# Input loading and the first norm as one stage of a two-block transformer kernel

## The chip, the cores and the metric

The kernel runs on one core of one Trainium2 chip. The metric is the device time of one execution in microseconds. Before the change three runs took 2965.21, 2969.78 and 2978.34 us; the median is 2969.78 us. A separate execution was taken with the hardware profiler, and all views come from it.

## The reference, cut to what matters

The reference runs a first block of two layers and a second block of two layers with a mixture of experts. The changed part is the very start of the first block: the RMS norm of the input rows (512 tokens of 1024 values, 32-bit floats), and the angles of the rotary embedding, which later stages use.

```python
def rmsnorm(x, g):
    xf = x.astype(jnp.float32)
    y = xf * lax.rsqrt(jnp.mean(xf * xf, axis=-1, keepdims=True) + EPS)
    return (y * g.astype(jnp.float32)).astype(x.dtype)

def rope(x, positions, theta):
    r = x.shape[-1]
    half = r // 2
    inv = jnp.power(jnp.float32(theta), -jnp.arange(half, dtype=jnp.float32) * (2.0 / r))
    ang = positions.astype(jnp.float32)[..., None] * inv
    ...
    c, s = jnp.cos(ang), jnp.sin(ang)

def first_block(x, p, positions, norm_g, ...):
    h = x
    for i in range(DEPTH):          # DEPTH = 2
        hn = rmsnorm(h, norm_g[i])
        if i % 2 == 0:
            m = even_layer(hn, i, positions, ...)   # begins with z = h @ w_in
        ...
```

## The kernel before, in words

The rows of hidden values lie in `g.h` with 128 tokens on the partitions: slot 0 is for 16 meta tokens, which the second block needs, slots 1 to 4 hold the 512 tokens, 1024 values each. `g.hT` is the transposed copy, with the 1024 features on the partitions in eight groups (KD = 8); matmuls read it. Weights come through a ring of four slots. `plan` numbers the chunks of weights, and `feed` issues the DMAs of the chunks up to a number on the SyncE queue, waiting before each until the earlier chunk of its slot has been used (line 192).

A stage is one `nc.Block()`: it gives each engine a program of its own, and at its end all engines wait for each other. Inside a stage the order is that of the code on each engine, tied by semaphores; nothing else plans it. A `Signal` counts up a semaphore and keeps a base from stage to stage, so that the same name can be used again.

`stage_load` is the first stage. SyncE issues five loads in this order: positions, constants (963 KB), all rows of `x` in one transfer (2048 KB), the gains of all norms, and the meta tokens, which wait until GpSimd has zeroed slot 0. All five count up one semaphore, and then `feed(sp, 3)` issues the first three weight chunks of the even layer. VectorE waits for all five (line 231), turns the positions into floats and works out the angles of 40 frequencies for four tiles of tokens: seven operations for the sine and seven for the cosine, each waiting for the one ahead of it (lines 242 to 254). ScalarE applies Sin to both results (line 260).

`stage_norm` is the second stage, called with the four tiles of `x`. ScalarE squares and sums rows 0 and 2 of the four (line 314), VectorE rows 1 and 3 (line 335). GpSimd works out each row's inverse root in two steps, a scale and add (line 276) and a power (line 280), in row order. ScalarE scales a row by its root (line 326) into one of two buffers, so that the third row waits until the first has been transposed. TensorE transposes a row in eight pieces of 128 columns into two of four PSUM banks (line 366), and VectorE moves the two banks to `g.hT` with the gain multiplied in (line 344); the third row's transposes wait until the first row's banks are moved.

The next stage, `stage_even_in`, issues small loads on SyncE (from line 595 on), multiplies the first weight chunk with `g.hT` on TensorE (line 374, four products of 512 columns, 64 matmuls), and reads the results with ScalarE (lines 623 and 625) after an exponential that depends on the small loads. Its products go round six PSUM banks.

Much later, each mixture-of-experts layer makes an `ExpertWeights`, whose loads have a semaphore for each buffer (lines 2323 and 2324); the change gives these other names.

Of the kernel before, what the change touches and what calls it, by code (L numbers as in the profile page):

```python
# [9 lines left out]
ALU = mybir.AluOpType  # L10
ACT = mybir.ActivationFunctionType
AX = mybir.AxisListType

P = 128
D = 1024
KD = D // P
SEQ, META = 512, 16
# [3 lines left out]
TILES = [(0, META)] + [(META + P * i, P) for i in range(SEQ // P)]  # L21
NT = [(P * i, P) for i in range(4)] + [(SEQ, TOKENS - SEQ)]
XT = [1, 2, 3, 4]
# [56 lines left out]
class Signal:  # L80


    def __init__(self, sem):
        self.sem, self.base, self.count = sem, 0, 0
# [114 lines left out]
    return ap1d.rearrange("(a n) -> a n", a=1).to_broadcast([P, n])  # L199


def stage_load(g):

    nc, a = g.nc, g.a
    loaded, angled, sined, chain, zeroed = g.sig("inputs_loaded", "angles_ready", "sines_ready", "vector_step", "padding_zeroed")
    g.sin = g.small[:, 0:160].rearrange("p (t f) -> p t f", t=4)
    g.cos = g.small[:, 160:320].rearrange("p (t f) -> p t f", t=4)
    mark = g.top
    pos_i = g.take(4).bitcast(I32)
    pos = g.take(4)  # L210
    ang, turns, red = g.take(4, 40), g.take(2, 160), g.take(2, 160)
    with nc.Block() as block:
        @block.sync
        def _(sp):
            sp.dma_start(pos_i, a["positions"].rearrange("b (t p) -> p (b t)", p=P), allow_slow_non_contiguous=True).then_inc(*loaded.up(16))
            sp.dma_start(g.const[:, :], a["constants"][:, 0:g.const_at["pool"][0]]).then_inc(*loaded.up(16))
            sp.dma_start(g.h[:, 1:5, :], a["x"].rearrange("b (t p) d -> p (b t) d", p=P)).then_inc(*loaded.up(16))
            sp.dma_start(g.gains[:, :], a["norm_gains"]).then_inc(*loaded.up(16))
            sp.wait_ge(*zeroed.at(1))
            sp.dma_start(g.h[0:META, 0, :], a["meta_tokens_2"]).then_inc(*loaded.up(16))  # L220
            g.feed(sp, 3)
            sp.wait_ge(*loaded.at(80))

        @block.gpsimd
        def _(pool):
            nc.gpsimd.memset(g.h[:, 0, :], 0.0).then_inc(*zeroed.up())
            nc.gpsimd.memset(g.small[:, 512:1024], 0.0).then_inc(*zeroed.up())

        @block.vector
        def _(dve):  # L230
            dve.wait_ge(*loaded.at(80))
            nc.vector.tensor_copy(pos, pos_i).then_inc(*chain.up())
            dve.wait_ge(*chain.last())
            nc.vector.tensor_tensor(ang, pos.unsqueeze(2).to_broadcast([P, 4, 40]), g.c("freq").unsqueeze(1).to_broadcast([P, 4, 40]), ALU.mult).then_inc(*chain.up())
            dve.wait_ge(*chain.last())
            flat = ang.rearrange("p t f -> p (t f)")
            magic = 1.5 * 2.0 ** 23
            c1 = 6.28125
            c2 = float(np.float32(TWO_PI - c1))
            c3 = float(TWO_PI - c1 - c2)  # L240
            for n, quarter in enumerate((0.0, 0.25)):
                nc.vector.tensor_scalar(turns[:, n, :], flat, 1 / TWO_PI, quarter, ALU.mult, ALU.add).then_inc(*chain.up())
                dve.wait_ge(*chain.last())
                nc.vector.tensor_scalar(turns[:, n, :], turns[:, n, :], magic, magic, ALU.add, ALU.subtract).then_inc(*chain.up())
                dve.wait_ge(*chain.last())
                nc.vector.scalar_tensor_tensor(red[:, n, :], turns[:, n, :], -c1, flat, ALU.mult, ALU.add).then_inc(*chain.up())
                dve.wait_ge(*chain.last())
                nc.vector.scalar_tensor_tensor(red[:, n, :], turns[:, n, :], -c2, red[:, n, :], ALU.mult, ALU.add).then_inc(*chain.up())
                dve.wait_ge(*chain.last())
                nc.vector.scalar_tensor_tensor(red[:, n, :], turns[:, n, :], -c3, red[:, n, :], ALU.mult, ALU.add).then_inc(*chain.up())  # L250
                dve.wait_ge(*chain.last())
                nc.vector.tensor_scalar(red[:, n, :], red[:, n, :], quarter * TWO_PI, 3.1415925, ALU.add, ALU.min).then_inc(*chain.up())
                dve.wait_ge(*chain.last())
                nc.vector.tensor_scalar(red[:, n, :], red[:, n, :], -3.1415925, None, ALU.max).then_inc(*angled.up())

        @block.scalar
        def _(act):
            for n, dst in enumerate((g.sin, g.cos)):
                act.wait_ge(*angled.at(n + 1))
                nc.scalar.activation(dst.rearrange("p t f -> p (t f)"), red[:, n, :], ACT.Sin).then_inc(*sined.up())  # L260
            act.wait_ge(*sined.at(2))
    g.top = mark


# [9 lines left out]
def inverse_root(g, pool, out, sums, scale, chain, done, times=None):  # L274

    g.nc.gpsimd.tensor_scalar(out, sums, scale, EPS, ALU.mult, ALU.add).then_inc(*chain.up())  # L276
    pool.wait_ge(*chain.last())
    power = g.c("power")[0:out.shape[0], 0:1].to_broadcast(list(out.shape))
    if times is None:
        g.nc.gpsimd.tensor_tensor(out, out, power, ALU.pow).then_inc(*done.up())  # L280
    else:
        g.nc.gpsimd.tensor_tensor(out, out, power, ALU.pow).then_inc(*chain.up())
        pool.wait_ge(*chain.last())
        g.nc.gpsimd.tensor_scalar(out, out, times, None, ALU.mult).then_inc(*done.up())
# [661 lines left out]
def plan_odd(g):  # L946
    w = g.a["od_w_in"][0]
    chunks = [g.plan(w[:, 0:448], KD, 448), g.plan(w[:, 2496:2504], KD, 8)]
    chunks += [g.plan(w[:, 960 + 512 * n:1472 + 512 * n], KD, 512) for n in range(3)]
    chunks += [g.plan(w[:, 448:960], KD, 512), g.plan(w[:, 2504:3016], KD, 512)]  # L950
    up = [g.plan(g.a["od_w_uq"][0], 2, HC * DQK), g.plan(g.a["od_w_ukv"][0], 1, 1024)]
    out = [g.plan(g.a["od_w_out"][0][:, 512 * n:512 * n + 512], KD, 512) for n in range(2)]
    return chunks, up, out
# [518 lines left out]
def stage_delta(g, ring_upto):  # L1472
# [45 lines left out]
    with nc.Block() as block:  # L1518
# [250 lines left out]
        def _(pool):  # L1769
# [21 lines left out]

            build(0)
            build(1)
            nc.gpsimd.memset(lo[0:64, :, :], 0.0).then_inc(*zeroed.up())
            build(2)
# [521 lines left out]
class ExpertWeights:  # L2317


    def __init__(self, g, layer):  # L2320
        self.up = [g.ring[:, 0:2, :].rearrange("p a (k n) -> p (a k) n", k=4), g.take(KD, D), g.take(KD, D)]
        self.down = [ap.rearrange("p (k n) -> p k n", k=4) for ap in (g.ring[:, 2, :], g.ring[:, 3, :])]
        self.up_in = [g.sig(f"up_loaded_{n}", f"up_second_loaded_{n}") for n in range(3)]
        self.down_in = g.sig("down_loaded_0", "down_loaded_1")
        self.wu, self.wd = g.a["moe_w_up_2"][layer], g.a["moe_w_down_2"][layer]

    def load_up(self, sp, e, n, half):
# [1233 lines left out]
def plan_first_half(g):  # L3561

    a = g.a
    even = [g.plan(a["ev_w_in"][0][:, 0:512], KD, 512)] + [g.plan(a["ev_w_in"][0][:, 512 + 384 * n:896 + 384 * n], KD, 384) for n in range(8)]
    even_out = [g.plan(a["ev_w_out"][0][:, 512 * n:512 * n + 512], KD, 512) for n in range(2)]
    return even, even_out


def plan_ple(g, layer):
    proj = g.plan(g.a["ple_w_proj"][layer], 2, D)  # L3570
    return [g.plan(g.a["ple_w_gate"][layer][:, 512 * n:512 * n + 512], KD, 512) for n in range(2)], proj


def build(nc, a, const_at):
    with ExitStack() as ctx:
        g = Program(nc, ctx, a, const_at)
        plans = {}
        plans["even"] = plan_first_half(g)
        plans["ple0"] = plan_ple(g, 0)
        plans["odd"] = plan_odd(g)  # L3580
        plans["ple1"] = plan_ple(g, 1)
        plans["fox"] = plan_fox(g)
        plans["hg"] = plan_hg(g)
        stage_load(g)
        even, even_out = plans["even"]
        stage_norm(g, XT, g.gain(0), even[3])
        stage_even_in(g, even, even_out[0] + 2)
        stage_even_attention(g, even_out[0] + 4)
        stage_out(g, XT, even_out, even_out[1] + 4)
        g.top = 0  # L3590
        gate, proj = plans["ple0"]
        stage_norm(g, XT, None, g.fed)
        stage_ple(g, 0, gate, proj, gate[1] + 4)
        odd_layer(g, plans["odd"])
        gate, proj = plans["ple1"]
        stage_norm(g, XT, None, g.fed)
        stage_ple(g, 1, gate, proj, gate[1] + 4)
        fox_layer(g, plans["fox"])
        moe_layer(g, 0, plans["hg"][0]["f", 1] + 1)
        hg_layer(g, plans["hg"])  # L3600
        moe_layer(g, 1, g.fed)
# [37 lines left out]
```

## Time and profile before

| what | value |
|---|---|
| median of three runs | 2969.78 us |
| time of the profiled execution | 2970.92 us |
| its span | 2969.1 us |
| mean granted TensorE clock | 0.93 |
| TensorE matmul busy | 2640.1 us (89%) |
| VectorE busy | 781.6 us (26%) |
| ScalarE busy | 536.3 us (18%) |
| GpSimd busy | 488.4 us (16%) |
| bytes moved by DMA | 532.34 MB, mean 179 GB/s |

The span is the time from the first to the last instruction of the profiled execution. Shares are averages over a long program whose stages have different limits, so the first stages are read from their own stretch: the timeline lists what each engine did and what ended its idle time, and the stretches give busy times, the granted clock of TensorE (1.00 is 2.4 GHz, 0.50 is 1.2 GHz) and what DMA moved.

### The profile page before, as it was taken

Reading aid. Unit: us, or ns where it says so; the run is one execution under the profiler, and the core shown is the slowest. Engines: PE = TensorE matmul, PEld = TensorE weight load, DVE = VectorE, ACT = ScalarE, POOL = GpSimd, SP = SyncE. Lnnn points to the kernel's source line nnn. Section 1 sums busy time; section 2 is a strip of 40 time slices with the busy share of each in tenths; the row PEclk is TensorE's granted clock in tenths of the full one; section 3 lists DMA queues with packets and bytes.
Section 4 is the critical chain, followed back from the end, with each engine's and each line's share of the span. In section 5 each row is a group of like instructions: output and inputs, shape, how many; then the busy total and the mean of one; then the engine's idle time right before and its main releaser. Section 6 shows DMA issues by size and latency. Waiting matters only on the chain. (4 is left out here: it accounts for less than half of the span.)

```text
span 2969.1 us, 37794 instructions
## 1 busy us (share of the span) xinstructions
PE 2640.1 (89%) x15472; PEld 1434.4 (48%) x15472; DVE 781.6 (26%) x1719; ACT 536.3 (18%) x1269; POOL 488.4 (16%) x710
## 2 busy tenths in 40 slices
PE   6997898989868999999699999959999879999994
PEld 3654445445564445466455555524445444544441
DVE  2305211333331032151411111120346341211112
ACT  2105101322230021250100001011244210100000
POOL 1526101034210122170000000020234100000001
PEclk9997898997969999998799999979999789999997
DMA  4221003101001041011699999963010059999996
GB/s 168 65 77 43 29 32 105 49 10 71 31 3 37 13 153 67 27 47 55 233 409 411 411 411 411 411 245 117 2 58 30 29 229 385 411 411 411 411 411 246
DMA packets 180226, 532.34 MB, mean 179 GB/s; under 512 B 21312, under 2 KB 31424, under 8 KB 180096
## 3 DMA queue, kind: packets, MB, share of 16 engines
q1 hardware_dynamic: 167488, 505.22, 44.0%
q10 hardware_dynamic: 10240, 16.79, 1.6%
q0 software_dynamic: 2368, 8.52, 0.8%
q8 instruction: 92, 1.51, 0.2%
q14 instruction: 38, 0.31, 0.0%
HBM read 507.26 MB, written 23.10 MB: 179 GB/s over the span
## 5 line engine op out<-in xcount | busy, mean ns | idle before, releaser
L374 PE MATMUL psum<-weight_ring,hidden_T 128*128 128x512 f32 (+3 forms) x1664 | 658.3, 553 | 15.1 <-DMA arena<-in_p_T 11.4
L374 PEld LDWEIGHTS psum<-weight_ring,hidden_T 128*128 128x128 f32 x1664 | 314.9, 195 | 333.7 <-issue 258.5
L2694 PE MATMUL psum<-hidden_T,arena 128*128 128x128 f32 x2304 | 287.9, 281 | 21.5 <-DVE hidden_T L2689 21.5
L2694 PEld LDWEIGHTS psum<-hidden_T,arena 128*128 128x128 f32 x2304 | 271.0, 194 | 70.7 <-issue 48.7
L2705 PE MATMUL psum<-arena,hidden_T 128*64 128x512 f32 x1344 | 295.8, 592 | 0.0
L2717 PE MATMUL psum<-weight_ring,hidden_T 128*64 128x512 f32 x1024 | 239.4, 610 | 39.1 <-DMA weight_ring<-in_moe_w_down 38.2
L2941 POOL DMA_INDIRECT arena<-expert_rows_out,arena x18 | 20.9, 1158 | 1087.3 <-issue 548.6
L2705 PEld LDWEIGHTS psum<-arena,hidden_T 128*64 128x64 f32 x1344 | 100.5, 137 | 188.1 <-issue 188.1
L2705 PE MATMUL psum<-weight_ring,hidden_T 128*64 128x512 f32 x704 | 155.0, 592 | 0.0
L2717 PEld LDWEIGHTS psum<-weight_ring,hidden_T 128*64 128x64 f32 x1024 | 72.1, 139 | 159.7 <-issue 138.5
L374 PE MATMUL psum<-weight_ring,arena 128*128 128x512 f32 (+2 forms) x320 | 122.6, 525 | 11.8 <-PEq L1017 10.8
L374 PE MATMUL psum<-hidden_T,weight_ring 128*128 128x512 f32 (+2 forms) x288 | 126.9, 599 | 3.5 <-PEq L299 3.5
L2835 DVE COPY arena<-psum 128x512 f32<-128x512 f32 x64 | 44.2, 691 | 306.6 <-PE psum L2717 306.6
L3182 PE MATMUL psum<-weight_ring,hidden_T 128*128 128x512 f32 x256 | 123.9, 614 | 0.0
L2699 DVE TENSOR_TENSOR hidden_T<-psum,norm_gains 128x512 f32<-128x512 f32 x64 | 44.2, 691 | 301.2 <-PE psum L2705 182.7
L2785 ACT ACTIVATE hidden_T<-psum 128x256 f32<-128x256 f32 x64 | 24.5, 383 | 547.4 <-PE psum L2705 547.4
L3174 PE MATMUL psum<-hidden_T,weight_ring 128*128 128x512 f32 x256 | 111.4, 595 | 4.0 <-ACT arena L3344 1.7
L276 POOL TENSOR_SCALAR arena<-arena 128x1 f32<-128x1 f32 (+6 forms) x90 | 22.4, 249 | 505.0 <-DVE arena L2098 101.3
L280 POOL TENSOR_TENSOR arena<-arena,constants 128x1 f32<-128x1 f32 (+6 forms) x90 | 101.3, 1126 | 7.5
L2705 PEld LDWEIGHTS psum<-weight_ring,hidden_T 128*64 128x64 f32 x704 | 52.7, 137 | 97.3 <-issue 97.1
L374 PEld LDWEIGHTS psum<-weight_ring,arena 128*128 128x128 f32 x320 | 58.0, 203 | 64.1 <-issue 62.1
L2785 ACT ACT_TABLE_LOAD x32 | 41.1, 1283 | 263.9 <-issue 244.1
(508 smaller groups left out, 2878.5 us busy)
## 6 DMA issues: line engine op xcount, KB each, us to landing
arena<-in_moe_w_up SPq DMA_DIRECT2D x84, 2048.0 KB, 24.0
weight_ring<-in_moe_w_down SPq DMA_DIRECT2D x64, 2048.0 KB, 24.0
weight_ring<-in_moe_w_up SPq DMA_DIRECT2D x44, 2048.0 KB, 23.4
expert_rows_out<-arena ACTq DMA_DIRECT2D x128, 128.0 KB, 5.6
weight_ring<-in_hg_w_in SPq DMA_DIRECT2D x8, 2048.0 KB, 10.6
weight_ring<-in_ev_w_in SPq DMA_DIRECT2D x8, 1536.0 KB, 6.8
weight_ring<-in_fox_w_in SPq DMA_DIRECT2D x6, 2048.0 KB, 8.1
weight_ring<-in_od_w_in SPq DMA_DIRECT2D x5, 2048.0 KB, 7.9
```

Of the source, the lines that this page charges most:

```text
L276: g.nc.gpsimd.tensor_scalar(out, sums, scale, EPS, ALU.mult, ALU.add).then_inc(*chain.up())
L280: g.nc.gpsimd.tensor_tensor(out, out, power, ALU.pow).then_inc(*done.up())
L374: last = nc.tensor.matmul(out, l, r, start=i == 0, stop=i == len(left) - 1)
L2694: last = nc.tensor.matmul(g.psum[:, c // 4, (c % 4) * P:(c % 4 + 1) * P], keep[:, i, c * P:(c + 1) * P], row[:, i, :], start=i == 0, stop= ...
L2699: return nc.vector.tensor_tensor(xT[:, a, :, :], g.psum[:, a, :].rearrange("p (k r) -> p k r", k=4), gain[:, 4 * a:4 * a + 4].unsqueeze(2) ...
L2705: last = nc.tensor.matmul(g.psum[64 * q:64 * q + 64, 2 + n, :].rearrange("p (s c) -> p s c", s=2), xT[:, k // 4, k % 4, ROWS * n:ROWS * n ...
L2717: last = nc.tensor.matmul(g.psum[64 * q:64 * q + 64, 6 + n, :], aT[:, k % 2, 64 * (k // 2):64 * (k // 2) + 64], down[b][:, k, 512 * q:512 ...
L2785: nc.scalar.activation(s, g.psum[:, 2 + n, 0:256], ACT.Silu).then_inc(silu.sem, 1)
L2835: nc.vector.tensor_copy(y[n], g.psum[:, 6 + n, :]).then_inc(y_placed.sem, 1)
L2941: g.nc.gpsimd.indirect_dma_start(out=yb[0:r, n, :], out_offset=None, in_=g.a["y_rows"], in_offset=bass.IndirectOffsetOnAxis(ap=dest[0:r, k ...
L3174: last = mm(bank(u % 2), w[:, k, (x % 4) * P:(x % 4 + 1) * P], g.hT[:, k, META:], **flags)
L3182: last = mm(bank(u % 2), g.hT[:, k, a:a + n], w[:, k, :], **flags)
```

## The change

The two stages become one, `stage_load_norm`. The five loads become eight with semaphores of their own: positions and constants share one, each of the four tiles of rows has one, and the gains and the meta tokens have one each. VectorE starts the angles when positions and constants are there, squares row 1 between the two halves of the angles and row 3 behind them, and then waits for the gains. ScalarE squares rows 0 and 2 as they land, scales all four rows into four buffers, and applies Sin behind that. GpSimd waits for positions and constants and works out the roots in row order. Transposes and moves stay as they were. The next stage's call is the same.

The eight semaphores of the expert weights take the names `piece_loaded_0` to `piece_loaded_7`, five of which the new stage uses first.

```diff
-def stage_load(g):
+def stage_load_norm(g, gain, ring_upto):
...
+    row_in = (row1, row2, row3, row4)
...
+    sq, rows = g.take(2, D), g.take(4, D)
+    ss, rs = g.take(4), g.take(4)
+    x = a["x"].rearrange("b (t p) d -> p (b t) d", p=P)
     with nc.Block() as block:
         @block.sync
         def _(sp):
...
-            sp.dma_start(g.h[:, 1:5, :], a["x"].rearrange("b (t p) d -> p (b t) d", p=P)).then_inc(*loaded.up(16))
-            sp.dma_start(g.gains[:, :], a["norm_gains"]).then_inc(*loaded.up(16))
+            for i in range(4):
+                sp.dma_start(g.h[:, 1 + i, :], x[:, i, :]).then_inc(*row_in[i].up(16))
+            sp.dma_start(g.gains[:, :], a["norm_gains"]).then_inc(*gains_in.up(16))
             sp.wait_ge(*zeroed.at(1))
-            sp.dma_start(g.h[0:META, 0, :], a["meta_tokens_2"]).then_inc(*loaded.up(16))
-            g.feed(sp, 3)
-            sp.wait_ge(*loaded.at(80))
+            sp.dma_start(g.h[0:META, 0, :], a["meta_tokens_2"]).then_inc(*meta_in.up(16))
+            g.feed(sp, ring_upto)
+            sp.wait_ge(*meta_in.at(16))
 
         @block.gpsimd
         def _(pool):
...
+            pool.wait_ge(*tables.at(32))
+            for i in range(4):
+                pool.wait_ge(*(squared_v if i % 2 else squared).at(i // 2 + 1))
+                inverse_root(g, pool, rs[:, i:i + 1], ss[:, i:i + 1], 1.0 / D, pchain, rooted)
 
         @block.vector
         def _(dve):
-            dve.wait_ge(*loaded.at(80))
+            dve.wait_ge(*tables.at(32))
...
             for n, quarter in enumerate((0.0, 0.25)):
...
                 nc.vector.tensor_scalar(red[:, n, :], red[:, n, :], -3.1415925, None, ALU.max).then_inc(*angled.up())
 
+                i = 2 * n + 1
+                dve.wait_ge(*row_in[i].at(16))
+                if n:
+                    dve.wait_ge(*squared_v.last())
+                nc.vector.tensor_tensor_reduce(out=sq[:, 1, :], in0=g.h[:, 1 + i, :], in1=g.h[:, 1 + i, :], scale=1.0, scalar=0.0,
+                                               op0=ALU.mult, op1=ALU.add, accum_out=ss[:, i:i + 1]).then_inc(*squared_v.up())
+            dve.wait_ge(*gains_in.at(16))
+            for i, t in enumerate(XT):
+                at, n = TILES[t]
+                for half in range(2):
+                    dve.wait_ge(*transposed.at(i + 1))
+                    src = g.psum[:, 2 * (i % 2) + half, :].rearrange("p (c n) -> p c n", c=4)
+                    nc.vector.tensor_tensor(g.hT[:, 4 * half:4 * half + 4, at:at + n], src, gain[:, 4 * half:4 * half + 4].unsqueeze(2).to_broadcast([P, 4, n]), ALU.mult).then_inc(*moved.up())
+
         @block.scalar
         def _(act):
+            for i in (0, 2):
+                act.wait_ge(*row_in[i].at(16))
+                if i:
+                    act.wait_ge(*squared.last())
+                nc.scalar.activation(sq[:, 0, :], g.h[:, 1 + i, :], ACT.Square, accum_out=ss[:, i:i + 1]).then_inc(*squared.up())
+            for i in range(4):
+                act.wait_ge(*rooted.at(i + 1))
+                nc.scalar.activation(rows[:, i, :], g.h[:, 1 + i, :], ACT.Copy, scale=rs[:, i:i + 1]).then_inc(*scaled.up())
             for n, dst in enumerate((g.sin, g.cos)):
                 act.wait_ge(*angled.at(n + 1))
                 nc.scalar.activation(dst.rearrange("p t f -> p (t f)"), red[:, n, :], ACT.Sin).then_inc(*sined.up())
             act.wait_ge(*sined.at(2))
+
+        @block.tensor
+        def _(pe):
+            for i in range(4):
+                pe.wait_ge(*scaled.at(i + 1))
+                if i >= 2:
+                    pe.wait_ge(*moved.at(2 * (i - 1)))
+                for c in range(KD):
+                    last = nc.tensor.transpose(g.psum[:, 2 * (i % 2) + c // 4, (c % 4) * P:(c % 4 + 1) * P], rows[:, i, c * P:(c + 1) * P], g.c("identity"))
+                last.then_inc(*transposed.up())
     g.top = mark
...
-        self.up_in = [g.sig(f"up_loaded_{n}", f"up_second_loaded_{n}") for n in range(3)]
-        self.down_in = g.sig("down_loaded_0", "down_loaded_1")
+        self.up_in = [g.sig(f"piece_loaded_{2 * n}", f"piece_loaded_{2 * n + 1}") for n in range(3)]
+        self.down_in = g.sig("piece_loaded_6", "piece_loaded_7")
...
-        stage_load(g)
         even, even_out = plans["even"]
-        stage_norm(g, XT, g.gain(0), even[3])
+        stage_load_norm(g, g.gain(0), even[3])
```

## Rows read from the trace of the kernel before

**Rows 1.** Page of the kernel before: span and instructions.

```profile
span 2969.1 us, 37794 instructions
```

**Rows 2.** Timeline before 31 us: start, length, engine, line, operation [idle before].

```profile
0.72 1.28 ACT L260 ACT_TABLE_LOAD   x1 [0.72 <-PEq L3618]
...
1.76 0.43 SPq L217 DMA_DIRECT2D hidden<-in_x  x1
...
3.45 8.45 SPq L193 DMA_DIRECT2D weight_ring<-in_ev_w_in  x3
12.34 0.17 DVE L232 CAST arena<-arena 128x4 f32<-128x4 int32 x1 [12.34 <-DMA hidden<-in_meta_tokens]
...
14.81 0.24 DVE L254 TENSOR_SCALAR arena<-arena 128x160 f32<-128x160 f32 x1
...
15.09 0.34 ACT L260 ACTIVATE small<-arena 128x160 f32<-128x160 f32 x1 [13.08 <-DVE arena L254]
...
16.87 0.24 DVE L254 TENSOR_SCALAR arena<-arena 128x160 f32<-128x160 f32 x1
...
17.94 1.06 ACT L314 ACTIVATE arena<-hidden 128x1024 f32<-128x1024 f32 x1 [0.45 <-PEq L212]
...
19.28 1.22 DVE L335 CUSTOM_DVE_ANT_0 arena<-hidden 128x1024 f32<-128x1024 f32 x1
19.46 1.48 POOL L280 TENSOR_TENSOR arena<-arena,constants 128x1 f32<-128x1 f32 x1
...
20.97 2.19 ACT L326 ACTIVATE arena<-hidden,arena 128x1024 f32<-128x1024 f32 x2 [0.70 <-POOL arena L280]
...
21.29 0.56 POOL L280 TENSOR_TENSOR arena<-arena,constants 128x1 f32<-128x1 f32 x1
...
22.17 6.22 PE L366 MATMUL psum<-constants,arena 128*128 128x128 f32 x32 [22.17 <-ACT arena L326]
...
27.41 2.48 DVE L344 TENSOR_TENSOR hidden_T<-psum,norm_gains 128x512 f32<-128x512 f32 x4 [0.24 <-PE psum L366]
...
30.22 29.40 PE L374 MATMUL psum<-hidden_T,weight_ring 128*128 128x512 f32 x64 [1.83 <-PEq L299]
```

**Rows 3.** Transfers issued before 62 us: size of each, us from issue to landing.

```profile
hidden<-in_x SPq DMA_DIRECT2D x1, 2048.0 KB, 9.6
weight_ring<-in_ev_w_in SPq DMA_DIRECT2D x1, 2048.0 KB, 14.1
constants<-in_constants SPq DMA_DIRECT2D x1, 963.0 KB, 5.0
...
hidden<-in_meta_tokens SPq DMA_DIRECT2D x1, 64.0 KB, 9.5
...
arena<-in_positions SPq DMA_DIRECT2D x1, 2.0 KB, 2.3
```

**Rows 4.** Stretches of the first stage: start:end, length, busy time (instructions) by engine, PEclk, DMA.

```profile
6.20:11.40 5.20, 0.00 (x0) 0.00 (x0) 0.00 (x0) 0.00 (x0) 0.00 (x0) 1.00 1.03 394
11.40:17.60 6.20, 0.00 (x0) 0.00 (x0) 4.30 (x16) 0.67 (x2) 0.00 (x0) 1.00 1.04 365
17.60:25.20 7.60, 3.03 (x14) 3.03 (x15) 3.49 (x6) 5.44 (x7) 3.89 (x8) 1.00 1.05 370
25.20:30.20 5.00, 3.19 (x20) 2.67 (x19) 4.04 (x7) 1.36 (x3) 0.02 (x1) 1.00 0.01 5
```

**Rows 5.** Timeline behind the first product's start.

```profile
35.30 0.20 DVE L640 TENSOR_SCALAR arena<-arena 128x64 f32<-128x64 f32 x1 [5.41 <-DMA arena<-in_ev_k_norm]
...
39.06 0.60 ACT L623 ACTIVATE arena<-psum 128x512 f32<-128x512 f32 x1 [1.66 <-PE psum L374]
```

**Rows 6.** Stretches around the first product, columns as in rows 4.

```profile
31.80:32.60 0.80, 0.80 (x2) 0.33 (x1) 0.00 (x0) 0.00 (x0) 0.00 (x0) 0.50 0.09 22
...
34.00:34.60 0.60, 0.60 (x3) 0.22 (x2) 0.00 (x0) 0.00 (x0) 0.00 (x0) 1.00 0.31 104
```

**Rows 7.** Weight loads from 34.1 to 58 us: count, busy, mean ns, idle before.

```profile
L374 PEld LDWEIGHTS psum<-hidden_T,weight_ring 128*128 128x128 f32 x56 | 10.6, 190 | 13.4 <-issue 13.4
```

More of the change, by code:

```diff
@@ L199, in row_of_all @@
     return ap1d.rearrange("(a n) -> a n", a=1).to_broadcast([P, n])
-def stage_load(g):
+def stage_load_norm(g, gain, ring_upto):
     nc, a = g.nc, g.a
-    loaded, angled, sined, chain, zeroed = g.sig("inputs_loaded", "angles_ready", "sines_ready", "vector_step", "padding_zeroed")
+    tables, row1, row2, row3, row4, gains_in, meta_in, angled, sined, chain, zeroed = g.sig(
+        "inputs_loaded", "piece_loaded_0", "piece_loaded_1", "piece_loaded_2", "piece_loaded_3", "gains_loaded", "piece_loaded_4", "angles_ready", "sines_ready",
+        "vector_step", "padding_zeroed")
+    squared_v, squared, rooted, scaled, transposed, moved, pchain = g.sig(
+        "rows_squared_by_vector", "rows_squared", "norm_ready", "rows_scaled", "rows_transposed", "transposed_moved", "gpsimd_step")
+    row_in = (row1, row2, row3, row4)
     g.sin = g.small[:, 0:160].rearrange("p (t f) -> p t f", t=4)
@@ L214, in _ @@
         def _(sp):
-            sp.dma_start(pos_i, a["positions"].rearrange("b (t p) -> p (b t)", p=P), allow_slow_non_contiguous=True).then_inc(*loaded.up(16))
-            sp.dma_start(g.const[:, :], a["constants"][:, 0:g.const_at["pool"][0]]).then_inc(*loaded.up(16))
-            sp.dma_start(g.h[:, 1:5, :], a["x"].rearrange("b (t p) d -> p (b t) d", p=P)).then_inc(*loaded.up(16))
-            sp.dma_start(g.gains[:, :], a["norm_gains"]).then_inc(*loaded.up(16))
+            sp.dma_start(pos_i, a["positions"].rearrange("b (t p) -> p (b t)", p=P), allow_slow_non_contiguous=True).then_inc(*tables.up(16))
+            sp.dma_start(g.const[:, :], a["constants"][:, 0:g.const_at["pool"][0]]).then_inc(*tables.up(16))
+            for i in range(4):
+                sp.dma_start(g.h[:, 1 + i, :], x[:, i, :]).then_inc(*row_in[i].up(16))
+            sp.dma_start(g.gains[:, :], a["norm_gains"]).then_inc(*gains_in.up(16))
             sp.wait_ge(*zeroed.at(1))
-            sp.dma_start(g.h[0:META, 0, :], a["meta_tokens_2"]).then_inc(*loaded.up(16))
-            g.feed(sp, 3)
-            sp.wait_ge(*loaded.at(80))
+            sp.dma_start(g.h[0:META, 0, :], a["meta_tokens_2"]).then_inc(*meta_in.up(16))
+            g.feed(sp, ring_upto)
+            sp.wait_ge(*meta_in.at(16))
         @block.gpsimd
```

## The prediction

> **What bounds the kernel now.** I read the page first, then the stretches of the first stage, the landing of its transfers, its timeline, and the rows around the first matmuls behind it. The span is 2969.1 us [rows 1]; the same execution's own time is 2970.92 us (1.8 us lie around the span), and the median of the three runs is 2969.78, 1.1 lower. The change touches only what runs before the first product of the even layer, which starts at 30.22 us [rows 2]: 1% of the time. In those 30 us the reader is to see a chain with no two links side by side. VectorE starts at 12.34, released by the meta tokens, the last of five transfers that share one semaphore; it works out the angles until 17.11 (16.87 + 0.24); a barrier between the two blocks passes; the first square starts at 17.94, the first scaling at 20.97, TensorE transposes from 22.17, and the last of four evictions that begin at 27.41 ends at 27.41 + 2.48 = 29.89. 0.33 us later, behind the next barrier, the product starts [rows 2].
>
> Nothing else has to come earlier for a shift to last: the product's first weights have landed at 3.45 + 14.1 = 17.55 [rows 2, 3], and the queue is empty from 25.2 on (5 GB/s) [rows 4]. So each microsecond taken from the start of the product should be taken from the whole.
>
> **The change part by part.** *When the rows land.* Positions are issued first and land 2.3 us later, constants 5.0 us after an issue just ahead of the rows', near 6.2, the rows at 1.76 + 9.6 = 11.4 [rows 2, 3]. Between 6.2 and 11.4 the queue moves 394 GB/s [rows 4], so these 2 MB take 5.2 us and a quarter 1.29. The pieces then land at about 7.5, 8.8, 10.1 and 11.4. Three more issues of 0.43 us [rows 2] put gains, meta tokens and the three weight chunks 1.3 us later into the queue's list, not on the wire: the rows keep it busy until 11.4, and the fourth piece is issued before 4. SyncE has nothing else to do until the next block, so that its feed ends near 13.2 instead of 11.9 (3.45 + 8.45 [rows 2]) is hidden. Nothing speaks for pieces earlier than these; at worst they count together at 11.4 (rival B) or with a latency each (rival C).
>
> *Angles.* They wait for 6.2 instead of 12.34. From the conversion to the end of the first half are 14.81 + 0.24 - 12.34 = 2.71 us, the second half takes 16.87 - 14.81 = 2.06 [rows 2]. First half: 6.2 to 8.9. Row 1, there since 8.8, is squared in 1.22 [rows 2]: to 10.2. Second half to 12.3, square of row 3 to 13.6. So 4.77 us of angles leave the chain; what VectorE can still hold up with them is the root of row 3.
>
> *ScalarE.* It squares row 0 from 7.5, waits for row 2 until 10.1 and squares it in 1.06 [rows 2], to 11.2. The scaling of row 0 stands behind that in its order, so it starts at 11.2, although the root is there by then.
>
> *GpSimd.* From a square's start to the end of its root are 19.46 + 1.48 - 17.94 = 3.0 us: row 0 at 10.5. A root that follows another takes 21.29 + 0.56 - 20.94 = 0.9 [rows 2]: row 1 at 11.4, row 2 at 12.3, row 3 (squared at 13.6) at 14.5. ScalarE scales two rows in 2.19 [rows 2], so they are ready at 12.3, 13.4, 14.5 and, started by the last root, 15.6.
>
> *Transposes and evictions.* Their count stays, so I take the block from the scaling's start at 20.97 over the first transpose (22.17) to 29.89 as one: 1.2 + 7.72 us [rows 2]. Started at 11.2 it has its first transpose at 12.4 and ends at 20.1. TensorE wants a row each 1.7 to 1.9 us (7.72 / 4 = 1.9), at 14.3, 16.2 and 18.1 against 13.4, 14.5 and 15.6: no wait. The first product starts at 20.1 + 0.33 = 20.4 instead of 30.22: 9.8 us earlier.
>
> *What comes late next, and what hides the rest.* The first weights land at 17.6, 2.8 us ahead; with that cover gone each microsecond of lateness is lost one for one. The two sines (0.34 each [rows 2]) now stand behind the scaling, at 15.6; if ScalarE loads another table for them (1.28, as at 0.72 [rows 2]) they end by 17.6, under evictions that last to 20.1: nothing. The next stage's small loads (key gain, lambda) are issued at 20.4 while chunks 1 and 2 are on the wire until 25.2; they land near 26 in place of 35.30 - 9.8 = 25.5, where VectorE waits for the key gain [rows 5]. ScalarE needs what follows from them before its first product at 39.06 - 9.8 = 29.3 [rows 5], and TensorE has six banks before it waits for ScalarE: nothing. VectorE's new waits for rows 1 and 3 have the second angles and the evictions queued behind them, which TensorE releases later anyway (14.4 at the earliest); its wait for the gains ends near 12. The renamed semaphores of the expert weights change only the value that is waited for: zero.
>
> Sum: -9.8 us, 2970.92 - 9.8 = 2961.1 by the profile, 2960.0 by the median.
>
> *The clock.* The product's first matmuls run at a granted clock of 0.50 (1.2 GHz), from 34.0 on at 1.00 (2.4 GHz) [rows 6], after 1.8 us without TensorE work. At the higher level one weight load follows another in (10.6 + 13.4) / 56 = 0.43 us [rows 7]; at half the clock that is 0.86. The 3.8 us at the lower level thus cost 1.9. The new stage ends with the same transposes and the same gap, so I keep the cost; it may go, or come twice: -1.9 to +1.9.
>
> **The rivals.** *B, the pieces count together*, all seen at 11.4. Row 0's root is ready at 14.4, it is scaled to 15.5, the block of 7.72 ends at 23.3, the gain is 6.6: 2963.2. Against it: the transfers of before land apart and in the order of their issue, 6.2, 11.4, 12.3 (2.78 + 9.5) [rows 3].
>
> *C, each piece pays a latency of its own*: the 2 KB of positions land 2.3 us after their issue [rows 3]; if no piece overlapped the next they would come 1.29 + 2.3 = 3.6 apart, row 2 at 17.0, row 3 at 20.6, and the weights at 20.6 + 6.2 = 26.8. Row 0 is scaled from 18.1, the block ends at 27.0, the product starts at 27.3: gain 2.9, 2966.9. Against it: from 6.2 to 25.2, over the borders of six transfers, the DMA share stays at 1.03 to 1.05 [rows 4], without a hole. The Trainium skill (DMA: Bandwidth & Descriptors, Bandwidth) speaks for this rival: it asks for transfers of 1 MiB and more, and the pieces have half of that; with its fixed 2.0 us each (Anatomy of one DMA, there for GpSimd's path) I estimate 3.2 us a piece. The trace shows queued transfers that hide such a cost.
>
> *D, GpSimd waits VectorE out*: the first power took 1.48 us beside a square of VectorE (19.28 to 20.50), a later one 0.56 [rows 2]. The root of row 0 now falls beside angles and squares that follow each other until 13.6. If it ended, as there, 0.44 us after VectorE stops (20.94 - 20.50), at 14.0, the first transpose would start at 15.2 and the gain be 7.0: 2962.8. Against it: small operations leave gaps. The Trainium skill (Advanced Engine Details and Errata, GPSIMD Details) has the rule: GpSimd shares a read and a write interface with VectorE and conflicts with operations on two SBUF inputs; three of the seven of an angle half are such.
>
> *E, slower*: TensorE stays at 1.2 GHz in the first chunk. Each of some 56 matmuls that now run at 2.4 GHz [rows 7] would cost 0.43 more. From 23 on the gain is eaten; all 56 cost 24: 2984. For it: the clock is at 0.50 when the product starts [rows 6], and weights still landing beside it (20.4 to 25.2) are new. Against: it rose after 3.8 us of the same matmuls, which come in the same order and without a wait.
>
> *F, more than forecast*: the clock is kept over the gap (9.8 + 1.9 = 11.7: 2958), and the three runs spread by 13 us (2965.2 to 2978.3), so that a median may fall some 5 us further: 2953.
>
> *G, it does not do what it says*: the stage ends earlier and the product waits all the same. Only its weights could do that, and they would have to land 10 us behind 20.4: 2970.
>
> **How the numbers follow.** Forecast 0.54, B 0.08, C 0.05, D 0.11, E 0.04, F 0.15, G 0.03. 0.5% (14.8 us) is about what a measurement of this kernel can tell from no change; the gain forecast is 0.33%. Faster by over that (under 2955) is the lower half of F and the runs' spread about the forecast: 0.14. Slower is E near its full price: 0.04. Within: 0.82. The range goes from F's 2953 over B, C and D to G's 2970.
>
> **What would show it.** Angles from near 6.2; ScalarE's first square near 7.5 and second near 10; first transpose near 12.4; 7.7 us from there to the last eviction; first matmul of the even layer at 20 to 21. At 23 to 24 it would be B (row 0's square near 11.4) or D (a first power of 3 us and more); near 27 it would be C. Behind the first matmul 2938.9 us should stay (2969.1 - 30.2); if that moves by 5 us or more, the forecast is wrong whatever the stage does.

## The result and the profile after

Over 18 runs each, the changed kernel takes 2958.98 us (2951.51 to 2966.14) and the kernel before 2969.9 us (2964.51 to 2978.34): the ratio is 0.9964, with a 95% interval of 0.9954 to 0.9974. 10.9 us are gained where 9.8 were forecast (2960.0). The interval lies wholly below 1, so the sign is clear; the gain of 0.36% is less than the 0.5% that the prediction took for the least that a measurement can tell. The profiled execution took 2956.24 us. Its page has, beside [rows 1]:

```profile
span 2954.4 us, 37799 instructions
...
PE 2633.1 (89%) x15472; PEld 1429.3 (48%) x15472; DVE 782.3 (26%) x1719; ACT 537.4 (18%) x1270; POOL 488.3 (17%) x710
```

The timeline of the changed kernel, from the landing of the constants to the first results of the next stage (start, length, engine, line, operation, idle before), which answers to [rows 2] and [rows 5]; the new line numbers are 245 to 267 for the angles, 273 for VectorE's square, 289 and 292 for ScalarE's square and scaling, 305 for the transposes, 281 for the evictions, 321 and 325 for the two steps of a root, 419 for the product:

```profile
6.38 0.17 DVE L245 CAST arena<-arena 128x4 f32<-128x4 int32 x1 [6.38 <-DMA constants<-in_constants]
...
7.72 1.06 ACT L289 ACTIVATE arena<-hidden 128x1024 f32<-128x1024 f32 x1 [5.71 <-DMA hidden<-in_x]
...
9.02 1.22 DVE L273 CUSTOM_DVE_ANT_0 arena<-hidden 128x1024 f32<-128x1024 f32 x1
9.04 1.24 POOL L321 TENSOR_SCALAR arena<-arena 128x1 f32<-128x1 f32 x1 [6.92 <-ACT arena L289]
...
10.28 1.06 ACT L289 ACTIVATE arena<-hidden 128x1024 f32<-128x1024 f32 x1 [1.42 <-DMA hidden<-in_x]
10.37 0.57 POOL L325 TENSOR_TENSOR arena<-arena,constants 128x1 f32<-128x1 f32 x1
...
11.30 0.56 POOL L325 TENSOR_TENSOR arena<-arena,constants 128x1 f32<-128x1 f32 x1
11.34 2.17 ACT L292 ACTIVATE arena<-hidden,arena 128x1024 f32<-128x1024 f32 x2
...
12.22 1.64 POOL L325 TENSOR_TENSOR arena<-arena,constants 128x1 f32<-128x1 f32 x1
12.23 1.22 DVE L273 CUSTOM_DVE_ANT_0 arena<-hidden 128x1024 f32<-128x1024 f32 x1
12.52 3.28 PEld L305 LDWEIGHTS psum<-constants,arena 128*128 128x128 f32 x16 [12.52 <-ACT arena L292]
12.53 4.66 PE L305 MATMUL psum<-constants,arena 128*128 128x128 f32 x24 [12.53 <-ACT arena L292]
...
13.89 2.19 ACT L292 ACTIVATE arena<-hidden,arena 128x1024 f32<-128x1024 f32 x2 [0.38 <-POOL arena L325]
...
16.10 1.28 ACT L295 ACT_TABLE_LOAD   x1
16.24 3.83 DVE L281 TENSOR_TENSOR hidden_T<-psum,norm_gains 128x512 f32<-128x512 f32 x6 [0.35 <-PE psum L305]
17.39 0.56 ACT L295 ACTIVATE small<-arena 128x160 f32<-128x160 f32 x2
17.65 0.86 PEld L305 LDWEIGHTS psum<-constants,arena 128*128 128x128 f32 x8 [0.70 <-issue]
...
20.39 10.11 PE L419 MATMUL psum<-hidden_T,weight_ring 128*128 128x512 f32 x23 [1.64 <-PEq L220]
...
27.64 0.20 DVE L685 TENSOR_SCALAR arena<-arena 128x64 f32<-128x64 f32 x1 [7.57 <-DMA arena<-in_ev_k_norm]
...
29.13 0.20 ACT L657 ACTIVATE arena<-arena 128x2 f32<-128x2 f32 x1 [7.50 <-DVE arena L690]
...
29.24 0.58 ACT L668 ACTIVATE arena<-psum 128x512 f32<-128x512 f32 x1
```

The reader is to see that the links which stood in a row before now stand beside each other: angles from 6.38 instead of 12.34, ScalarE's first square at 7.72, released by the first piece of the rows, its second at 10.28, the first transpose at 12.53 instead of 22.17, the last eviction at 16.24 + 3.83 = 20.07 instead of 29.89, and the product at 20.39 instead of 30.22. That is 9.83 us.

Transfers and stretches, with the columns of [rows 3] and [rows 4]:

```profile
hidden<-in_x SPq DMA_DIRECT2D x4, 512.0 KB, 7.2
weight_ring<-in_ev_w_in SPq DMA_DIRECT2D x1, 2048.0 KB, 12.8
```

```profile
6.20:11.40 5.20, 0.00 (x0) 0.00 (x0) 4.64 (x15) 2.26 (x5) 2.10 (x4) 1.00 1.04 400
11.40:17.60 6.20, 4.66 (x24) 4.21 (x24) 4.60 (x10) 5.79 (x7) 3.03 (x5) 1.00 1.04 359
...
20.80:21.60 0.80, 0.80 (x3) 0.38 (x2) 0.00 (x0) 0.80 (x1) 0.00 (x0) 1.00 1.06 373
```

While the four pieces land, the queue moves 400 GB/s, as it moved 394 before; the first weights land at 5.02 + 12.8 = 17.8. At 20.8 the granted clock is 1.00 (2.4 GHz): this execution did not pay the slow start of the product that the execution of [rows 6] paid.

The spans differ by 2969.1 - 2954.4 = 14.7 us, 4.9 more than the stage gained. 1.7 of these are that start of the product (the first transposes of the next stage come 11.5 us earlier in place of 9.8). The remaining 3.2 us arise after 221 us and are less than what two executions of one program differ by, as the table after the experiments shows.

### The profile page after: what moved, and what is told of

The parts are those of the page before. It is cut to its first block and busy times, and to the rows that moved or that the text cites. A ratio compares the mean times of both kernels' runs of the same rounds, so it can differ in the third digit from the quotient of the medians.

```text
span 2954.4 us, 37799 instructions
## 1 busy us (share of the span) xinstructions
PE 2633.1 (89%) x15472; PEld 1429.3 (48%) x15472; DVE 782.3 (26%) x1719; ACT 537.4 (18%) x1270; POOL 488.3 (17%) x710
## 5 line engine op out<-in xcount | busy, mean ns | idle before, releaser
L419 PE MATMUL psum<-weight_ring,hidden_T 128*128 128x512 f32 (+3 forms) x1664 | 658.3, 553 | 15.0 <-DMA arena<-in_p_T 11.3
```

The source lines that it names most:

```text
L419: last = nc.tensor.matmul(out, l, r, start=i == 0, stop=i == len(left) - 1)
```

## The experiments

In each, the first product's start tells what the stage costs; the time of the whole kernel spreads over 13 us and does not. Each is one profiled execution, and what shifts the start from one execution to the next is the landing of the transfers: the same rows in one transfer landed at 11.4 us in both profiles of the kernel before, at 11.6 with only the angles early, and at 12.2 in the next run.

**The rows in one transfer.** The changed stage, but rows in one piece on one semaphore.

```diff
-            for i in range(4):
-                sp.dma_start(g.h[:, 1 + i, :], x[:, i, :]).then_inc(*row_in[i].up(16))
+            sp.dma_start(g.h[:, 1:5, :], x).then_inc(*row1.up(16))
-    row_in = (row1, row2, row3, row4)
+    row_in = (row1, row1, row1, row1)
```

> The changed stage with the rows in one transfer on one semaphore; all else stays. Theory (the pieces let squares and scaling begin before the last row is there): all rows count near 11.4 us, ScalarE squares rows 0 and 2 until 13.8, scales row 0 to 15.0, first transpose near 15.0 instead of 12.53, and with 7.9 us from there the first product of the even layer starts near 22.9 instead of 20.39. Rival (TensorE and the evictions set the end, the pieces are hidden): first product at 20.4 to 20.8. Second rival (a transfer of a quarter costs a latency of its own, which one transfer saves): rows earlier than 11.4 by 1 us or more, first product below 22.

From the timeline of that kernel:

```profile
12.21 1.06 ACT L288 ACTIVATE arena<-hidden 128x1024 f32<-128x1024 f32 x1 [10.21 <-DMA hidden<-in_x]
...
15.69 4.66 PE L304 MATMUL psum<-constants,arena 128*128 128x128 f32 x24 [15.69 <-ACT arena L291]
...
23.55 8.82 PE L418 MATMUL psum<-hidden_T,weight_ring 128*128 128x512 f32 x20 [1.65 <-PEq L220]
```

The product starts at 23.55 us, 3.16 later than with pieces. The theory holds; the number is 0.65 later than expected because the rows landed at 12.2 in this execution, not at 11.4. From their landing to the product are 11.34 us, so with rows at 11.4 it would start at 22.7: the pieces are worth some 2.4 us, and 3.16 with the late landing. The second rival falls, as no row came 1 us earlier. What one transfer can save is smaller: the last of the four pieces landed at 12.03 in the changed kernel (issued at 3.43, 8.6 us before), 0.6 behind the 11.4 of one transfer in the kernel before.

**The angles late.** The changed stage, with VectorE's first wait as before.

```diff
             dve.wait_ge(*tables.at(32))
+            for piece in (*row_in, gains_in, meta_in):
+                dve.wait_ge(*piece.at(16))
```

> The changed stage, but VectorE starts the angles only when rows, gains and meta tokens have landed, as before the change. Theory (4.8 us of angles are the larger half of the gain): angles from 12.6, row 1 squared by 16.6, row 3 by 20.0, its root at 20.9, scaled at 22.0, first product near 25.4: of the 9.8 us about 4.8 are left. Rival (angles beside scaling and transposes cost nothing, the early squares on ScalarE are enough): first product at or below 21.5.

```profile
13.13 0.17 DVE L247 CAST arena<-arena 128x4 f32<-128x4 int32 x1 [13.13 <-DMA hidden<-in_meta_tokens]
...
18.99 1.22 DVE L275 CUSTOM_DVE_ANT_0 arena<-hidden 128x1024 f32<-128x1024 f32 x1
...
20.13 2.48 DVE L283 TENSOR_TENSOR hidden_T<-psum,norm_gains 128x512 f32<-128x512 f32 x4
...
21.56 2.85 PE L307 MATMUL psum<-constants,arena 128*128 128x128 f32 x16 [0.43 <-DVE hidden_T L283]
...
26.34 6.23 PE L421 MATMUL psum<-hidden_T,weight_ring 128*128 128x512 f32 x10 [1.93 <-PEq L220]
```

The product starts at 26.34: without early angles 3.9 us of the gain are left, where the theory said 4.8 (25.4). Of the 0.9 between them, 0.5 is the last transfer, which came at 13.1 instead of 12.6. The rival falls: row 3 is squared only at 18.99, behind both halves of the angles. The theory had the path behind that wrong, though: it let the scaling of row 3 set the end. VectorE's evictions stand behind its square of row 3 and begin at 20.13; the transposes of row 2 wait for the first of them until 21.56, while row 3, scaled by 22.31, is ready before TensorE is done with row 2.

**The angles early and nothing else.** The kernel before, with a semaphore of their own for positions and constants.

```diff
...
-            dve.wait_ge(*loaded.at(80))
+            dve.wait_ge(*tables.at(32))
```

> The kernel before with one edit: positions and constants have a semaphore of their own and VectorE's angles wait for that alone; two stages, rows in one transfer. Theory: angles from 6.3 to 11.1, the stage ends with the meta tokens near 12.5, first square near 12.9 (17.94 before), first product near 25.2 (30.22 before), so 5.0 us from one wait and the other 4.8 us of the change from pieces and the missing barrier. Rival (the barrier's end is set by something else than the angles, the feed of the weights for one, which ends at 11.9): no less than 27.

```profile
6.49 0.17 DVE L232 CAST arena<-arena 128x4 f32<-128x4 int32 x1 [6.49 <-DMA constants<-in_constants]
...
11.31 0.34 ACT L260 ACTIVATE small<-arena 128x160 f32<-128x160 f32 x1 [1.73 <-DVE arena L254]
13.14 1.06 ACT L314 ACTIVATE arena<-hidden 128x1024 f32<-128x1024 f32 x1 [1.50 <-PEq L212]
...
24.84 7.53 PE L374 MATMUL psum<-hidden_T,weight_ring 128*128 128x512 f32 x17 [1.65 <-PEq L299]
```

The first square is at 13.14 instead of 17.94 and the product at 24.84: 5.38 us from one wait (expected 5.0). The rival, a barrier held by the feed of the weights, named 27 and falls. The angles are done at 11.3, before the rows and meta tokens are there, so the whole of them can lie under the transfers.

The three together split the 9.83 us: 5.38 for the angles' wait (30.22 to 24.84), 1.29 left for one stage in place of two, with the work in its order (24.84 to 23.55), 3.16 for the pieces (23.55 to 20.39). This split is rough. With rows at 11.4 in the kernel with one transfer the last two terms would be 2.1 and 2.4, and the middle one is a remainder that no run changes by itself. It also depends on the order: taken from the whole change, the angles' wait costs 5.95 us (26.34 against 20.39, with the last transfer 0.5 later than expected).

**TensorE busy ahead of its work.** The changed stage, with 36 transposes of the identity into four unused banks from the landing of the constants on.

```diff
         def _(pe):
+            pe.wait_ge(*tables.at(32))
+            for n in range(36):
+                nc.tensor.transpose(g.psum[:, 4 + n // 4 % 4, n % 4 * P:(n % 4 + 1) * P], g.c("identity"), g.c("identity"))
             for i in range(4):
```

> The changed stage; TensorE first does 36 transposes of the identity into four banks that this stage does not use, from the landing of the constants on (about 6.4 to 12). Theory (the transposes of rows stand 0.21 us apart since TensorE comes from idleness, and they pace the end): they then stand 0.11 us apart, 0.9 us a row instead of 1.7, the last eviction ends near 18.4 and the first product starts near 18.7, at a granted clock of 1.00. Rival (scaling on ScalarE and evictions on VectorE set the pace): first product at 20.0 to 20.4 though the transposes are faster.

```profile
6.47 5.91 PE L302 MATMUL psum<-constants 128*128 128x128 f32 x36 [6.47 <-DMA constants<-in_constants]
...
12.57 0.86 PEld L308 LDWEIGHTS psum<-constants,arena 128*128 128x128 f32 x8 [0.43 <-ACT arena L292]
...
13.78 5.02 DVE L281 TENSOR_TENSOR hidden_T<-psum,norm_gains 128x512 f32<-128x512 f32 x8 [0.25 <-PE psum L308]
...
19.12 13.12 PE L422 MATMUL psum<-hidden_T,weight_ring 128*128 128x512 f32 x30 [1.65 <-PEq L220]
```

Eight loads of row 0 take 0.86 us, against sixteen in 3.28 for rows 0 and 1 of the changed kernel: 0.11 apart instead of 0.21. The product starts at 19.12, 1.27 us earlier, where the theory said 1.7 and the rival 0.4 at most. Both halves are true: TensorE's pace was the bound, and with it gone VectorE is, which evicts eight times in a row without a gap (13.78 to 18.80).

**Both kernels once more.** The kernel before and the kernel after, unchanged.

> The kernel before, unchanged, profiled once more. Theory (the first product's start at a granted clock of 0.50 belongs to how the stage ends, transposes done 1.8 us ahead of it): matmuls of the product again 0.86 us apart for its first 3 to 4 us, first product at 30.0 to 30.4. Rival (it falls differently from one execution to the next): the product starts at 1.00 here, its matmuls 0.43 apart from the first.

> The kernel after the change, unchanged, profiled and timed once more beside the versions below. Theory: first product at 20.3 to 20.6, at a granted clock of 1.00 as in its first profile; ratio to before near 0.9964. Rival (the clock at the product's start is chance): matmuls 0.86 us apart at its start this time.

The stretch of the kernel before that stands in [rows 6] with a granted clock of 0.50, in its second profile; and the product's line in the timelines of both:

```profile
31.80:32.60 0.80, 0.80 (x3) 0.34 (x2) 0.00 (x0) 0.00 (x0) 0.00 (x0) 1.00 0.09 22
```

```profile
30.23 4.10 PE L374 MATMUL psum<-hidden_T,weight_ring 128*128 128x512 f32 x9 [1.65 <-PEq L299]
```

```profile
20.41 13.97 PE L419 MATMUL psum<-hidden_T,weight_ring 128*128 128x512 f32 x32 [1.65 <-PEq L220]
```

The start of the product repeats to 0.02 us (30.23 and 20.41), in the kernel before with some luck: its angles began at 12.53 instead of 12.34, and faster transposes took the 0.19 us back. The clock does not repeat: the same program starts its product at 1.00 here and at 0.50 in its first profile. My theory, that every execution of it pays the slow start, falls; the changed kernel was at 1.00 both times, the kernel with late angles was at 0.50 again (weight loads 0.85 us apart from 27.67 to 30.23). How the stage ends is not ruled out as the cause: these two slow starts are the two with the longest idle time of TensorE ahead of the product, 1.83 and 1.93 us, where the other eight profiles have 1.64 to 1.72. No run changes that time alone, so the cause stays open. Over six runs the changed kernel took 2957.59 us, a ratio of 0.9955 (0.994 to 0.997) to 11 runs of before (2970.09).

**The constants in two parts.** Identity, power and frequencies (169 columns of 1926) ahead of the rows, the rest behind the first weight chunk; `freq` moves to the third place among the constants for it.

```diff
...
-            sp.dma_start(g.const[:, :], a["constants"][:, 0:g.const_at["pool"][0]]).then_inc(*tables.up(16))
+            rest_in = g.sig("piece_loaded_5")
+            first, all_of = g.const_at["causal"][0], g.const_at["pool"][0]
+            sp.dma_start(g.const[:, 0:first], a["constants"][:, 0:first]).then_inc(*tables.up(16))
...
+            g.feed(sp, 1)
+            sp.dma_start(g.const[:, first:all_of], a["constants"][:, first:all_of]).then_inc(*rest_in.up(16))
             g.feed(sp, ring_upto)
             sp.wait_ge(*meta_in.at(16))
+            sp.wait_ge(*rest_in.at(16))
```

> The changed stage with the constants in two transfers: identity, power and angle frequencies (169 columns of 1926) ahead of the rows, the rest behind the first weight chunk. Theory (the stage is bound by the landing of rows through one queue, and 880 KB at about 400 GB/s stand ahead of them): constants near 4 us, rows 2.2 us earlier than after the change, first transpose near 10.3 instead of 12.53, first product near 18.2 instead of 20.39. Rival (the angles and squares on VectorE or the weights set the end): first product no earlier than 19.8.

```profile
4.31 0.17 DVE L250 CAST arena<-arena 128x4 f32<-128x4 int32 x1 [4.31 <-DMA constants<-in_constants]
...
9.71 1.06 ACT L294 ACTIVATE arena<-hidden 128x1024 f32<-128x1024 f32 x1 [1.77 <-DMA hidden<-in_x]
...
11.95 6.58 PE L310 MATMUL psum<-constants,arena 128*128 128x128 f32 x32 [11.95 <-ACT arena L297]
...
15.43 2.86 PEld L310 LDWEIGHTS psum<-constants,arena 128*128 128x128 f32 x16 [0.20 <-ACT arena L297]
...
20.24 10.11 PE L424 MATMUL psum<-hidden_T,weight_ring 128*128 128x512 f32 x23 [1.72 <-PEq L220]
```

```profile
3.00:4.00 1.00, 0.00 (x0) 0.00 (x0) 0.00 (x0) 0.00 (x0) 0.00 (x0) 1.00 0.57 137
4.00:5.00 1.00, 0.00 (x0) 0.00 (x0) 0.62 (x3) 0.00 (x0) 0.00 (x0) 1.00 0.98 365
```

The product starts at 20.24, only 0.15 us earlier: my expectation of 18.2 missed, in two terms. Constants were there at 4.31, but row 2 came at 9.71, 0.57 us earlier instead of 2.2. From 3 to 4 us the queue moved 137 GB/s, against 300 in the changed kernel; that does not settle why, as the kernel below, with the same loads up to the rows, moved 120 there and had row 2 at 8.63. So 1.08 us of the miss differ between two executions of the same loads, and the cause is open. And the transposes came to the fast spacing later (the last sixteen loads took 2.86 us; in the changed kernel 0.93 and 0.86 for eight each), so that from the first transpose to the product 8.29 us passed instead of 7.86. The rival's number came true and its reason did not: neither VectorE nor the weights were late.

**Both.** The constants split, the wait for their rest at VectorE's start in the next stage, and the 36 transposes.

> The constants split as in the kernel above, with the wait for their rest moved to VectorE's start in the next stage, and 36 transposes of the identity on TensorE from the landing of the first part on. Theory (both shifts add up, 2.2 and 1.3 us): first product near 16.9, and about 13.3 us from the kernel before, ratio 0.9955, 3.5 us below the changed kernel. Rival (the first weight chunk, now landing near 15.6, or TensorE's extra work is in the way): first product above 18.

```profile
4.12 0.17 DVE L249 CAST arena<-arena 128x4 f32<-128x4 int32 x1 [4.12 <-DMA constants<-in_constants]
...
8.63 1.06 ACT L293 ACTIVATE arena<-hidden 128x1024 f32<-128x1024 f32 x1 [1.40 <-DMA hidden<-in_x]
...
10.88 2.13 PE L312 MATMUL psum<-constants,arena 128*128 128x128 f32 x16 [1.16 <-ACT arena L296]
...
12.08 5.02 DVE L285 TENSOR_TENSOR hidden_T<-psum,norm_gains 128x512 f32<-128x512 f32 x8 [0.26 <-PE psum L312]
...
17.42 13.11 PE L426 MATMUL psum<-hidden_T,weight_ring 128*128 128x512 f32 x30 [1.65 <-PEq L220]
```

The product starts at 17.42, 2.97 us ahead of the changed kernel (expected 3.5): row 2 is there at 8.63, 1.65 earlier than in the changed kernel, and the transposes run at the fast spacing again. The whole kernel took 2957.19 us over six runs, a ratio of 0.9945 (0.9929 to 0.9962), beside 2957.59 for the changed kernel on the same chip: three microseconds in the stage that the whole does not resolve. So it is the shortest first stage, but not shown to be the faster kernel.

Taking each profiled execution apart at the first product, and at the first scores of the attention two stages on (line 851 of the changed kernel), shows why:

| kernel | span | first product | what follows | of it, to the first scores | from there to the end |
|---|---|---|---|---|---|
| before | 2969.1 | 30.22 | 2938.9 | 202.7 | 2736.2 |
| before, again | 2972.6 | 30.23 | 2942.4 | 201.0 | 2741.4 |
| angles early only | 2961.8 | 24.84 | 2937.0 | 201.0 | 2736.0 |
| angles late | 2962.4 | 26.34 | 2936.1 | 202.7 | 2733.4 |
| rows in one transfer | 2957.7 | 23.55 | 2934.2 | 200.9 | 2733.2 |
| after | 2954.4 | 20.39 | 2934.0 | 201.0 | 2733.0 |
| after, again | 2950.7 | 20.41 | 2930.3 | 201.0 | 2729.3 |
| TensorE busy ahead | 2949.4 | 19.12 | 2930.3 | 201.0 | 2729.3 |
| constants in two parts | 2956.4 | 20.24 | 2936.2 | 201.0 | 2735.2 |
| both | 2956.1 | 17.42 | 2938.7 | 201.0 | 2737.7 |

Whatever the stage gains or loses is still there 201 us behind its end, to 0.1 us; only the two slow starts of the product add 1.7. So a microsecond taken from the product's start is still taken there, the 2.97 us of the last kernel included. What hides it in the whole comes later: the same work, but for one wait in the last kernel, takes 2729 to 2741 us from there on, and two executions of one program differ by 5.2 (before) and 3.7 us (after).

The forecast's condition, 2938.9 that should stay within 5 us, held in the median (2958.98 less 1.8 around the span and 20.4 is 2936.8) and just held in the first profile (2934.0); in the second (2930.3) it did not, so its 5 us were narrower than the scatter. The three executions of the old form (two stages) average 2939.4 us behind the first product, the seven of the new 2934.3; the medians of the timed runs leave 1.1 us of it (2969.9 - 1.8 - 30.2 = 2937.9 against 2936.8). The scatter goes along with TensorE's mean granted clock: of the 11 runs of before, the one of 2964.55 us had 0.934 and the one of 2978.78 had 0.927, and the three profiles of the old form stand at 0.929 to 0.930, the seven of the new at 0.931 to 0.934. Whether the change has any part in that is not shown.

## Where the prediction was right, and where not

The bound was read rightly: a chain in the first 30 us, and nothing behind it that takes the gain back (201.0 us to the first scores in both profiles of the changed kernel and in the second of the kernel before).

*Landing.* Pieces at 7.5 and 10.1 by the forecast, 7.72 and 10.28 by the squares they released. Rivals B and C fall with that; with all rows counted together the product started at 23.55 and not at 20.39. The last piece landed at 12.03 and not at 11.4; VectorE came to it only at 12.23, so this cost nothing.

*Angles.* First half to 9.1 (forecast 8.9), square of row 1 to 10.24 (10.2), square of row 3 to 13.45 (13.6).

*ScalarE and GpSimd: two terms mis-sized, both hidden.* Row 0's root came at 10.94 (forecast 10.5) and row 2's at 13.86 (forecast 12.3). The step of the forecast was that each root after the first takes 0.9 us. The lines of the timeline say why not: the scale step of row 0 took 1.24 us at 9.04, beside VectorE's square (9.02 to 10.24), the power of row 2 took 1.64 at 12.22, beside the other square (12.23 to 13.45), while powers at 10.37 and 11.30, with operations of the angles around them, took 0.57 and 0.56. So rival D had a true half: GpSimd waits for VectorE's square, one instruction long, and not for the whole chain. Rows 2 and 3 were scaled at 15.0 and 16.1 instead of 14.5 and 15.6; TensorE began its last eight transposes at 17.65, held by an eviction, so it cost nothing. The Trainium skill (Advanced Engine Details and Errata, GPSIMD Details) says that GpSimd conflicts with VectorE's operations on two SBUF inputs; the traces agree for the square (0.19 becomes 1.24), and for the angles' short operations with two inputs they show 0.08 us at most (a power of 0.63 in the kernels with rows in one transfer and with late angles).

*Transposes and evictions.* The block from the first transpose to the last eviction was taken over at 7.72 us and took 7.54 (12.53 to 20.07); TensorE did not wait for rows.

*Covers.* The forecast's table load did come, 1.28 us at 16.10, and the sines ended at 17.95 under the evictions. The small loads of the next stage were later than forecast: VectorE got the key gain at 27.64, not near 26; the queue, with the weights ahead of them, still moved 344 GB/s until 25.6. The exponential that ScalarE owes came at 29.13, and the first product, complete 16 matmuls of 0.43 us after 20.39 and so at 27.3, was read at 29.24: some 1.9 us late. TensorE has six banks and did not wait. The cover held, but the forecast had counted on a slack of three microseconds that was not there, as it left the product at its slow start.

*The clock.* Left in the sum as unchanged with 1.9 us either way; it went in this execution. The kernel before shows both starts, and what decides between them stays open.

*E, F and G.* The clock did not stay at 1.2 GHz (E), the weights were there (G), and what goes beyond 9.8 us in the median, 1.1, lies inside the interval of 7.7 to 13.7 us that the ratio gives; no cause for it is shown.

The rule that spoke for rival C, to ask for transfers of 1 MiB and more (the Trainium skill, DMA: Bandwidth & Descriptors, Bandwidth), does not decide here: quarters of 512 KB queued behind each other moved at 400 GB/s and brought the product 2.4 to 3.2 us forward.

## What to carry to other kernels

A semaphore shared by all loads of a stage makes its first instruction wait for the last byte of all; give each consumer the semaphore of what it reads, and put work that needs only small tables under the large transfer. Where a change touches one stage only, read the start of the next stage's first instruction, and look further on whether the lead is kept: here it was, to 0.1 us over 201 us, while the whole kernel spread over 13. Take the landing of the transfers beside it before a difference is put down to the change: the same loads landed 0.8 to 1.1 us apart in single profiles. Work a stage out from its in-order engines and from the landing times of the old queue: the rows that ScalarE waits for, the angles and the transposes came within 0.3 us.

## What the runs showed of the hardware that I had not expected

The granted clock in the stretches stands at 1.00 from the start of every span, also where weight loads stand 0.21 us apart that later stand 0.11 apart; in the first stage the spacing is to be read and not that column. TensorE kept busy with transposes that nobody reads made the useful ones twice as fast (1.27 us for a stage of 20), and one VectorE square held a GpSimd step of 0.19 us for 1.24.
